# Mixing x's rows with the linear attention's scores: one fp32 product, or three products of split operands

**Profiler page.** How to read it: one execution, slowest core, us unless ns; L and a number is a source line. 1 busy time by engine, 2 the same in 40 slices (tenths; PEclk the granted TensorE clock), 3 DMA queues, 4 the chain that set the end, 5 groups by cost and what they waited for, 6 DMA issues and landing times.

```text
span 347.1 us, 5945 instructions; the slowest of 8 cores (342.7 to 347.1 us)
## 1 busy us (share of the span) xinstructions
PE 232.7 (67%) x2303; PEld 154.9 (45%) x2303; DVE 200.1 (58%) x638; ACT 97.9 (28%) x198; POOL 103.5 (30%) x117
## 2 busy tenths in 40 slices
PE   7999999999999993752333632336543343835984
PEld 5888889998777681420000410002220010602753
DVE  2671465879114087458775568765478756556543
ACT  2665327515311134110411111410112311312224
POOL 5561000640000034432334433334432333432301
PEclk9999999999999997865555565555955555675999
DMA  7999999999994799999999999999999999999930
GB/s 193 308 317 315 270 294 317 321 315 268 332 343 158 198 319 335 330 325 347 332 335 340 338 336 333 302 317 330 333 338 329 340 314 342 328 342 331 325 120 15
DMA packets 17115, 104.34 MB, mean 301 GB/s; under 512 B 2240, under 2 KB 3392, under 8 KB 5824
## 3 DMA queue, kind: packets, MB, share of 16 engines
q0 software_dynamic: 9504, 67.11, 57.7%
q1 hardware_dynamic: 7584, 36.85, 33.9%
HBM read 103.70 MB, written 0.26 MB: 300 GB/s over the span
## 4 chain that ended last, share of the span: by engine, by line
PE 43%; DMA 31%; DVE 17%; ACT 5%; issue 3%; DVEq 0%; POOLq 0%; ACTq 0%
DMA expert_row<-uv,expert 29%; PE bank L574 10%; DVE expert_row L1380 7%; PE bank L539 5%; PE bank L648 4%; PE bank L838 4%; PE bank L833 4%; PE bank L519 3%; PE bank L507 2%; PE bank L508 2%; PE bank L509 2%; ACT gelu L1053 2%; DVE diag L1385 2%; DVE hit L1357 2%; DMA gains_x_t_first_weights<-first 2%
## 5 line engine op out<-in xcount | busy, mean ns | idle before, releaser
L833 PE MATMUL bank<-expert_row,diag 128*32 128x256 f32 x512 | 62.3, 573 | 105.3 <-DVE diag L1385 102.1
L480 POOL DMA_INDIRECT expert_row<-uv,expert x62 | 72.5, 1170 | 168.5 <-PE bank L833 113.6
L1380 DVE SCALAR_TENSOR_TENSOR expert_row<-expert_row,xf 128x1024 f32<-128x1024 f32 x64 | 78.3, 1223 | 38.2 <-DMA expert_row<-uv,expert 37.8
L833 PEld LDWEIGHTS bank<-expert_row,diag 128*32 128x32 f32 x512 | 14.2, 133 | 145.6 <-issue 145.4
L1053 ACT ACTIVATE gelu<-acts,h_rstd 128x1 f32<-128x1 f32 x64 | 18.8, 294 | 159.4 <-DVE expert_row L1380 159.3
L1385 DVE TENSOR_SCALAR diag<-dup,gelu,gate 128x32 f32<-128x32 f32 x64 | 22.1, 345 | 31.9 <-ACT gelu L1053 31.5
L539 PE MATMUL bank<-w_raw,h_gained_t 128*32 128x256 f32 (+1 forms) x512 | 25.9, 352 | 0.9 <-DVE h_gained_t L1273 0.5
L539 PEld LDWEIGHTS bank<-w_raw,h_gained_t 128*32 128x32 f32 x512 | 19.1, 120 | 6.3 <-issue 2.6
L507 PE MATMUL bank<-w_high,xg_t_high 128*128 128x256 f32 x64 | 18.4, 288 | 0.0
L508 PE MATMUL bank<-w_low,xg_t_high 128*128 128x256 f32 x64 | 18.1, 283 | 0.0
L509 PE MATMUL bank<-w_high,xg_t_low 128*128 128x256 f32 x64 | 18.1, 283 | 0.0
(11 more groups left out here) (251 smaller groups left out, 379.9 us busy)
## 6 DMA issues: line engine op xcount, KB each, us to landing
w_raw<-weights SPq DMA_DIRECT2D x25, 1024.0 KB, 14.0
x_t_first_weights<-first SPq DMA_DIRECT2D x7, 640.0 KB, 12.9
x_rows<-x SPq DMA_DIRECT2D x4, 512.0 KB, 20.2
w_ple<-w_ple SPq DMA_DIRECT2D x2, 512.0 KB, 13.0
keys_t<-keys_t SPq DMA_DIRECT2D x1, 1024.0 KB, 16.5
expert_row<-uv,expert POOLq DMA_INDIRECT x62
gains_x_t_first_weights<-first SPq DMA_DIRECT2D x1, 656.0 KB, 6.1
bias<-bias_near SPq DMA_DIRECT2D x1, 384.0 KB, 15.3
```

Of the source, the lines that this page charges most:

```text
L480: nc.gpsimd.indirect_dma_start(row[j % RING][:], None, ins["uv"], bass.IndirectOffsetOnAxis(ap=expert[:, j:j + 1], axis=0)).then_inc(s_row ...
L833: mm(acc[r // 2][quarter[q], 0:UC], diag[j % DIAGS][:], row[j % RING][:, D + q * UC:D + (q + 1) * UC], start=(j % SIDE_PAIRS == 0), stop=( ...
L1380: V_.scalar_tensor_tensor(out=u, in0=u, scalar=1.0, in1=XF[g][:], op0=ALU.mult, op1=ALU.mult, accum_out=acts[:, j:j + 1]).then_inc(s_dot, 1)
```

**Timings so far.**

| | before |
|---|---|
| median of 3 runs | 349.32 us (348.4 to 349.46) |
| the profiled execution: its time, its span | 348.82 us, 347.1 us |
| span of the eight cores | 342.7 to 347.1 us |
| TensorE busy | 232.7 us, 67% |
| VectorE busy | 200.1 us, 58% |
| ScalarE busy | 97.9 us, 28% |
| GpSimd busy | 103.5 us, 30% |
| DMA | 104.34 MB, mean 301 GB/s |
| chain that ended last | PE 43%, DMA 31%, DVE 17%, ACT 5% |

**Reference program.**

```python
cum = jnp.cumsum(g, axis=3)
a = jnp.einsum('bhnid,bhnjd->bhnij', q * jnp.exp(cum - mid), k * jnp.exp(mid - cum))
o_intra = jnp.einsum('bhnij,bhnje->bhnie', jnp.where(causal, a, 0.0), v)
...
o = o_intra + o_inter
...
h = h + jnp.concatenate([o_gla, o_att], axis=-1) @ w_out[i]
h = h + peer_ffn(rms_norm(h, norm_ffn[i]), peer_wq[i], peer_subkeys[i], peer_u[i], peer_v[i])
```

**Modification.**

`mix_x` takes fp32r parts of both operands: high times high, low times high, high times low. ScalarE makes the high part of x's rows, VectorE the low part, written over the rows; the scores are split in the same way when they are evicted. The high parts of x's rows lie where units 8 and 9 lay, the low scores where a part of w_ple lay. So units 8 and 9 change slots and are loaded later, and 14, 20 and w_ple as well.

```diff
 SPLITS = (U_AV, U_AV + 1)
-RAWS = {0: (U_AV, 20), 1: (1, 12, LAST), 2: (3, 13), 3: (5, 14), 4: (8, 21), 5: (9, 22), 6: (U_GV, 25), 7: (U_AV + 1, 18),
+RAWS = {0: (U_AV, 8, 21), 1: (1, 12, LAST), 2: (3, 13), 3: (5, 9, 22), 4: (20,), "row5": (14,), 6: (U_GV, 25), 7: (U_AV + 1, 18),
         8: (19,), 9: (U_GV + 1, 26), 10: (23,), 11: (24,), "row1": (16,), "row2": (17,), "row3": (15,)}
...
     HS, junk = at("h_final_squares", [P, UC], b + 14 * KB), at("squares_out", [P, UC], b + 15 * KB)
-    L, AT = at("log_part", [P, NP, SEQ], b + 12 * KB), at("gla_scores_t", [P, GLA_HEADS, NT * CHUNK], b + 12 * KB)
+    L, ATH = at("log_part", [P, NP, SEQ], b + 12 * KB), at("gla_scores_t_high", [P, GLA_HEADS, NT * CHUNK], b + 12 * KB, F32R)
     hit = at("hit", [P, FOUND, NCAND], b + 12 * KB)
     G = at("log_gates", [P, NP, SEQ], b + 16 * KB)
+    ATL = at("gla_scores_t_low", [P, GLA_HEADS, NT * CHUNK], b + 16 * KB, F32R)
 
...
     XR = [at(f"x_rows{t}", [P, D], w_at + 8 * KB * (10 + t // 2) + t % 2 * 4 * KB) for t in range(NT)]
+    XRH = [at(f"x_rows_high{t}", [P, D], w_at + 8 * KB * (4 + t // 2) + t % 2 * 4 * KB, F32R) for t in range(NT)]
+    XRL = [at(f"x_rows_low{t}", [P, D], w_at + 8 * KB * (10 + t // 2) + t % 2 * 4 * KB, F32R) for t in range(NT)]
     place_at = {f"row{j}": a + 8 * KB * j for j in range(RING)} | {j: w_at + 8 * KB * j for j in range(SLOTS)}
...
     XI = own("x_own_t", [P, ND, CHUNK])
-    causal = own("causal", [P, CHUNK], I32)
+    causal, AT = own("causal", [P, CHUNK], I32), own("gla_scores_t_last", [P, GLA_HEADS, CHUNK])
     eps = own("eps", [P, 1])
...
         sem("att_normalised")
+    s_xrh, s_xrl, s_ath, s_at = sem("x_rows_high_made"), sem("x_rows_low_made"), sem("gla_scores_high"), sem("gla_scores_steps")
     s_sq, s_mt, s_rb = sem("gla_squared"), sem("gla_out_steps"), sem("rstd_rows_made")
...
             unit(U_AV + 1)
-            unit(8)
-            unit(9)
             unit(U_GV)
...
             sp.wait_ge(*ps.is_full("aq1"))
-            unit(14)
+            unit(9)
             sp.wait_ge(*ps.is_full(("av", 0, NT - 1)))
-            unit(20)
-            sp.wait_ge(s_chain_d, 6)
-            for k in range(KE):
-                sp.dma_start(w_emb[k][:], ins["w_ple"][:, k * D:(k + 1) * D]).then_inc(s_emb, 16)
+            unit(8)
             sp.wait_ge(*ps.is_full(("av", 1, NT - 1)))
...
             sp.dma_start(keys_t[:].rearrange("p u n -> p (u n)"), ins["keys_t"]).then_inc(s_keys, 16)
+            unit(14)
             sp.wait_ge(*ps.is_full("og0"))
...
             sp.wait_ge(*ps.is_full(("ax", ND - 1)))
+            unit(20)
             unit(23)
+            for k in range(KE):
+                sp.dma_start(w_emb[k][:], ins["w_ple"][:, k * D:(k + 1) * D]).then_inc(s_emb, 16)
             sp.wait_ge(*ps.is_full("wo0"))
...
                         pe.wait_ge(*ps.was_read(f"gla_s{m}"))
-                    for t in range(NT):
-                        pe.wait_ge(s_x[t], 16)
+                    pe.wait_ge(s_at, NP + 2)
+                    pe.wait_ge(s_xrh, NT)
+                    pe.wait_ge(s_xrl, NT)
                 pe.wait_ge(*ps.is_free(("ax", d)))
+                o = ps.at(("ax", d))[:, 0:UC]
                 for t in range(NT):
-                    last = mm(ps.at(("ax", d))[:, 0:UC], XR[t][:, d * P:(d + 1) * P], AT[:, :, t * CHUNK:(t + 1) * CHUNK],
-                              start=(t == 0), stop=(t == NT - 1))
+                    now = slice(t * CHUNK, (t + 1) * CHUNK)
+                    mm(o, XRH[t][:, block[d]], ATH[:, :, now], start=(t == 0), stop=False)
+                    mm(o, XRL[t][:, block[d]], ATH[:, :, now], start=False, stop=False)
+                    last = mm(o, XRH[t][:, block[d]], ATL[:, :, now], start=False, stop=(t == NT - 1))
                 last.then_inc(*ps.made(("ax", d)))
...
             value_rows(0, 0)
+            act.wait_ge(*ps.is_full("ak1"))
+            for t in range(NT):
+                A(XRH[t][:], XR[t][:], ACT.Copy).then_inc(s_xrh, 1)
             halves("gq")
-            act.wait_ge(*ps.is_full("ak1"))
             high(U_AV + 1)
...
             value_rows(1, 2)
+            past = (NT - 1) * CHUNK
+            for m in range(NP):
+                name, heads = f"gla_s{m}", slice(2 * m, 2 * m + 2)
+                act.wait_ge(*ps.is_full(name))
+                s = ps.at(name)[:].rearrange("p (t h i) -> p h t i", t=NT, h=2)
+                A(ATH[:, heads, 0:past].rearrange("p h (t i) -> p h t i", t=NT - 1), s[:, :, 0:NT - 1, :], ACT.Copy).then_inc(s_ath, 1)
             for h in range(HP):
...
 
+            def x_rows_low(t):
+                dve.wait_ge(s_xrh, t + 1)
+                V_.tensor_tensor(XRL[t][:], XR[t][:], XRH[t][:].bitcast(F32), ALU.subtract).then_inc(s_xrl, 1)
+
             def value_rows(half, t):
...
             scaled(KT[:, 3, :], "ak3")
+            x_rows_low(0)
             value_rows(0, 1)
+            x_rows_low(1)
             dve.wait_ge(*ps.is_full("gq_t"))
...
                 V_.tensor_tensor(QC[:, m, 1, :], QC[:, m, 0, :], mid, ALU.subtract).then_inc(s_chain_d, 1)
+            x_rows_low(2)
             dve.wait_ge(s_chain_a, 6)
...
             dve.wait_ge(s_kq, 3)
-            V_.memset(AT[:, :, (NT - 1) * CHUNK:NT * CHUNK], 0.0).then_inc(s_at0, 1)
+            V_.memset(AT[:], 0.0).then_inc(s_at0, 1)
             dve.wait_ge(s_const, 6)
...
             value_rows(1, 1)
+            x_rows_low(3)
             value_rows(1, 3)
...
                 s = ps.at(name)[:].rearrange("p (t h i) -> p h t i", t=NT, h=2)
-                V_.tensor_copy(AT[:, heads, 0:past].rearrange("p h (t i) -> p h t i", t=NT - 1), s[:, :, 0:NT - 1, :])
-                V_.copy_predicated(AT[:, heads, past:past + CHUNK], causal[:].unsqueeze(1).broadcast_to([P, 2, CHUNK]),
-                                   s[:, :, NT - 1, :]).then_inc(*ps.read(name))
+                dve.wait_ge(s_ath, m + 1)
+                V_.copy_predicated(AT[:, heads], causal[:].unsqueeze(1).broadcast_to([P, 2, CHUNK]), s[:, :, NT - 1, :]).then_inc(s_at, 1)
+                earlier = [part[:, heads, 0:past].rearrange("p h (t i) -> p h t i", t=NT - 1) for part in (ATL, ATH)]
+                V_.tensor_tensor(earlier[0], s[:, :, 0:NT - 1, :], earlier[1].bitcast(F32), ALU.subtract).then_inc(*ps.read(name))
+            dve.wait_ge(s_at, NP)
+            V_.tensor_copy(ATH[:, :, past:], AT[:]).then_inc(s_at, 1)
+            dve.wait_ge(s_at, NP + 1)
+            V_.tensor_tensor(ATL[:, :, past:], AT[:], ATH[:, :, past:].bitcast(F32), ALU.subtract).then_inc(s_at, 1)
 
```

**Outcome.** Run time stayed within half a per cent, up by 0.44%.

The change makes the kernel slower. Over 21 runs each, the kernel before took 348.64 us (median) and the changed kernel 350.42 us; the ratio is 1.0044, with a 95% interval of 1.0033 to 1.0055. (The 349.32 us further up are the median of the first 3 of those runs.) The ratio leaves out one slow run of the changed kernel (361.79 us, with the cores of one die at a lower clock); the two medians by themselves lie 1.8 us or 0.51% apart. The forecast was 349.0 us against those 349.32 us, a little faster; the kernel became 0.44% slower.

What follows compares the result with a forecast made beforehand. The prediction took DMA's idle time to bound the kernel: 8.0 us of lost time out, 8 us in, TensorE's gain largely given back, 0.3 us off, giving 349.0 us. Range 346.6 to 351.5 us.

Steps and rivals of the forecast that it cites:

- the new products save 3.5 us in the mixing, of which 1.9 to 3.5 us arrive: TensorE's mixing of x's rows: eight blocks take 11.5 us instead of 14.98; TensorE reaches the expert stage 1.9 to 3.5 us earlier.
- the new wait for ScalarE's eviction: At the first use of a mixed block: splitting the scores delays ScalarE's eviction, so TensorE waits some 1.6 us.
- DMA's idle time counts: Expert rows live on DMA at some 330 GB/s to the end, so how long DMA stands idle sets the time.
- the moved loads leave it empty near 68 to 76 us for 8 us: Ahead of the issue at 76.10 us: with 3.1 MB moved behind it, the queue runs empty near 68 us, 8 us lost.
- the splitting would not hold up TensorE ahead of the mixing: Ahead of the mixing: low parts of x's rows mostly fill VectorE's idle time, such as 1.43 us before its row at 65.97.
- the old idle stretch gives back 8.0 us and the new one takes 8 us: DMA's lost time: moved loads fill the later hole from 104 us on, 8.0 us out; the queue empties earlier, 8 us in.
- 0.3 us taken off for TensorE: Whole kernel: TensorE's gain is largely given back as a longer wait for expert rows, leaving 0.3 us off.
- The prediction's way to slower: At the expert stage: cold queue start at 76 us and overhang delay first rows by 2 us more, 351.2 us; slower 0.30.

**Why the prediction was wrong.**

**The main cause.** The change moves 3.1 MB of loads from ahead of an issue that waits for TensorE (near 76 us) to behind it. DMA then stands empty for 6.5 to 8 us on each core, from 68.5 to 70.5 us on, where before it stood for no more than 0.5 us: at 70 to 80 us one core moved 31 GB/s where it had moved 320. Later the moved loads fill the old idle stretch near 105 to 120 us. By 125 us 0.4 MB for each core are still missing, and with the old stretch goes the idle time of DMA that an earlier TensorE could have shortened. The expert stage that follows streams from HBM at 331 to 334 GB/s nearly to the end, so it pays for lost bytes, and it hardly matters any more how early TensorE arrives. With the loads moved alone, and the fp32 mixing kept, the kernel took 347.55 us against 345.97 us, a ratio of 1.0043 (1.0026 to 1.0059); the full change has 1.0044 (1.0033 to 1.0055).

**That the new products save 3.5 us in the mixing, of which 1.9 to 3.5 us arrive: mis-sized.** The forecast took 0.12 us for a product of split operands, 1.44 us for the twelve of a block, from a stretch in which such products follow each other, and held it against the 1.92 us of an old block that stands between two groups of the value product. The products do take 0.12 us. But a block of mixing with the fp32 matmuls of the value product behind it now repeats every 2.21 us where it took 2.52 us, which is 0.31 us saved for a block and not 0.48. The chain of before (start us, us, what):

```profile
90.35 0.59 PE bank L660 x8
90.94 1.92 PE bank L648 x8
92.86 0.59 PE bank L660 x8
93.45 1.93 PE bank L648 x8
```

The timeline of after shows where the rest stays (start us, us, engine, line):

```profile
91.03 0.66 PE L667 MATMUL bank<-w_raw,gla_mixed_x_t 128*64 128x128 f32 x8 [1.01 <-ACT gla_mixed_x_t L988]
91.62 0.39 PE L654 MATMUL bank<-gla_scores_t_high,x_rows_high 128*128 128x256 f32 x1
91.84 0.28 PE L655 MATMUL bank<-gla_scores_t_high,x_rows_low 128*128 128x256 f32 x1
91.96 0.28 PE L656 MATMUL bank<-gla_scores_t_low,x_rows_high 128*128 128x256 f32 x1
...
93.03 0.28 PE L656 MATMUL bank<-gla_scores_t_low,x_rows_high 128*128 128x256 f32 x1
93.24 0.66 PE L667 MATMUL bank<-w_raw,gla_mixed_x_t 128*64 128x128 f32 x8
93.83 0.39 PE L654 MATMUL bank<-gla_scores_t_high,x_rows_high 128*128 128x256 f32 x1
```

The first product behind an fp32 matmul holds the next one off for 0.22 us (91.62 to 91.84), the others for 0.12; and 0.21 us pass from the last product to the next fp32 matmul. The first three blocks save 0.8 us, the five behind them 1.5 us, and the new wait for ScalarE's eviction (1.01 us, forecast as 1.6) takes 1.0 us back. On the slowest core TensorE needs 26.55 us from the GLA scores to the end of the mixing, where it had needed 27.87 us: 1.3 us gained.

**That DMA's idle time counts, and that the moved loads leave it empty near 68 to 76 us for 8 us: right.** The hole came where it was forecast, and the cores moved 2.70 MB less from 60 to 80 us on the average, 8.1 us at 332 GB/s. That the splitting would not hold up TensorE ahead of the mixing held as well: the GLA scores start between 74.5 and 76.5 us on the eight cores, before the change between 74.5 and 75.9 us (means 75.3 and 75.2 us), and the first gather is issued at 122.6 us in their mean, 1.2 us earlier than before.

**That the old idle stretch gives back 8.0 us and the new one takes 8 us, with 0.3 us taken off for TensorE: this step failed.** The two were taken as equal, and the small rest was given to the side of the gain. Averaged over the cores, the changed kernel moved 173.9 GB/s from 60 to 80 us where it had moved 309.1, and 334.8 where it had moved 208.9 from 105 to 125 us: 2.70 MB out and 2.52 MB back. With the smaller differences of the other stretches ahead of 125 us, 0.4 MB are missing, worth 1.2 us at 332 GB/s. The metric takes the slowest core, and there a whole megabyte is missing (3.15 MB out, 2.08 MB back). Its DMA was still full of weights when the first gather was issued (342 GB/s from 120 to 125 us), and its first dot product began 2.8 us later though the gather was issued at the same time. The mean span rose by 0.9 us and the longest by 1.6 us. The prediction's way to slower had the first expert rows 2 us later, from a cold start of the queue and the overhang of the loads; the wait from the first gather to the first dot product did grow from 9.6 to 11.4 us in the mean of the cores, though a cold start was not shown apart. The forecast itself gave this term nothing.

**TensorE's gain is worth nothing here, and 2.0 us elsewhere.** With the new mixing and all its splitting, but the loads in their old places (low parts left out, for want of room), the kernel took 347.00 us against 348.82 us, a ratio of 0.9943 (0.9923 to 0.9964). There the first gather came 1.5 us earlier than before and the first dot product 1.7 us earlier, in the mean of the cores of one profiled execution; in the full change the gather came 1.2 us earlier and the dot product 0.6 us later. If the costs of the two halves added, the full change would stand at 0.9943 x 1.0043 = 0.9986; it measured 1.0044. Behind the moved loads the new mixing is worth nothing, to within some 0.7 us by the two intervals. The added 6 us on VectorE and 4.5 us on ScalarE are therefore not what made it slower.

**How far the cause is shown.** Issuing half a megabyte of the changed kernel's loads 38 us earlier, into the hole, brought the ratio from 1.0044 to 1.0014. Putting two of the three moved megabytes back, in the kernel with the fp32 mixing, left 1.0013 (0.9996 to 1.0030). The first interval (1.0001 to 1.0028) lies clear of that of the full change. Both point to the empty stretch and not to slots or late units. On the slowest core TensorE's chain of waits has no wait for a load between 76.6 and 123.7 us either. Not separated by a run is how much of the loss is the total of missing bytes and how much the queue of weights in front of the first rows. With the loads moved alone the mean span of the cores rose by 1.1 us and the longest by 1.5 us, over all runs, so a wider spread between the cores is the smaller part.

In the Trainium skill, "HBM Reference", section "Specifications (TRN2)", about 358 GB/s are given as what a core effectively gets when both cores of a pair stream. This trace stays below it over a long stretch, with 331 to 334 GB/s on each core from 125 to 330 us; single stretches of 5 us lie above it, at most 402 GB/s on one core from 115 to 120 us. The Trainium skill's "FP8 and Floating Point Precision", section "TensorE Precision Notes", counts four passes for an fp32 product. The trace comes near it: 5.38 us for twelve fp32 products in a row are 0.45 us each, against 0.12 us.

**What to carry to other kernels.**

Where a late stage streams at the memory's rate, read an earlier change by the bytes it delays, not by the engine time it saves: here 1.3 us of TensorE time were bought with 8 us of empty queue, and the idle stretch that the moved loads filled later did not quite pay for it. When buffers for a faster stage take slots from prefetched loads, add up what is in the queue at each wait of the issuing engine; if it runs dry before the wait ends, move something into the gap first, even a small load (half a megabyte gave back some 1.0 us). And do it for the slowest core, not for the mean.

**What had not been expected of the hardware.**

Alternating TensorE between the mixing and the value product is not free. Behind an fp32 group the first fp32r product costs 0.10 us more, and the next fp32 matmul comes about 0.09 us later than another product would: 0.19 us for a block. The kernel before, with fp32 on both sides, paid for the change too: a block took 1.92 us between groups of the value product and 1.79 us in a row (5.38 us for three), 0.13 us more. So the change between groups has a price by itself; whether the change of type adds the other 0.06 us was not separated by a run.

In the kernel with the loads moved alone, TensorE stood still twice on core 0 between matmuls of one group, for 1.02 and 3.16 us, and waited for nothing that the profile shows; DMA was full at that time. Its chain of waits:

```profile
114.02 4.88 PE bank L538 x86
118.90 1.02 issue
119.92 1.05 PE bank L538 x10
...
124.74 1.43 PE bank L746 x43
126.17 3.16 issue
129.33 1.14 PE bank L746 x19
```

On that core the first dot product came at 139.7 us, against 133.5 to 135.0 us on the seven others. The kernel before shows 0.36 us of such time in this stage on its slowest core. What TensorE waited for stays open.
